# Norm broadcasts, the x of pass 2 and the halo row's x issued at other points of pass 1 in a decoder trunk on 8 cores

## The chip, the cores and the metric

The kernel runs on all 8 cores of one Trainium2 chip. Each core has TensorE (PE, matrix products), VectorE (DVE), ScalarE (ACT), GpSimd (POOL) and SyncE (SP), each with an instruction stream of its own; SP computes nothing here and only issues DMAs, POOL issues others between its own small operations. Both feed the same 16 DMA engines. The metric is the device time in microseconds (us) of the slowest core, as a median over runs.

## The reference

One layer: an input projection feeds sliding-window attention and a gated linear recurrence, whose outputs are gated, merged, projected and normalised; a gated feed-forward part with a short convolution follows. It runs on a prompt of 16384 tokens (plus 16 learned meta tokens) and on a sample group of 128 sequences of 8 tokens.

```
qa, ka, va, hq, hf, hi, hg, ga, gb = split_columns(x @ w_in_l)
o_attn, attn_state = attn_fn(...)            # window 128, sinks, meta tokens always visible
q, k, v, log_f = hgrn_gates(hq, hf, hi, lb)
o_hg, hg_state = hgrn_fn(q, k, v, log_f)     # recurrence, a 128x128 state per head
o_hg = rms_norm(o_hg.reshape(B, T, HG_VWIDTH), norm_g_l).astype(x.dtype) * jax.nn.silu(hg)
merged = jax.nn.sigmoid(ga) * o_attn + jax.nn.sigmoid(gb) * o_hg
x = layer_norm(DEEPNORM_ALPHA * x + merged @ w_out_l, ln1_g_l, ln1_b_l)
ffn_out, conv_state = conv_ffn(x, conv_buf, w_up_l, conv_w_l, conv_b_l, w_down_l)
x = layer_norm(DEEPNORM_ALPHA * x + ffn_out, ln2_g_l, ln2_b_l)
```

## The kernel before

Each core takes 2048 prompt tokens in four passes of 512 (st = 1 to 4). A shorter pass 0 before them works on the 512 tokens ahead of the core's share and on the core's 128 sample tokens. Two rows of 128 tokens are carried from pass 0 into later passes: the halo row (row 3 of pass 0, the tokens just ahead of the core's share) is finished in pass 1, the sample row (row 4) in pass 3. In those passes the gates are computed for five rows instead of four, the carried row first.

The order of the work is a list written out by hand (`ORDER`, made by `step_order`), pairs of a pass and a step. Every engine walks through the same list and takes the parts of each step that are its own, so the place of a step in the list sets its place in the stream of PE, ACT, DVE, POOL and SP alike. A stream is in order: an instruction that waits holds up all behind it. In the first part of a pass, `mixers`, a list of dense pieces (`dense`, projections on PE) is woven one for one with a list `back` of attention and recurrence pieces.

Weights come in 34 units of 1 MB in bf16 (`U_F` ... `U_DN`), through three slots `wbuf`. At the step ("unit", u) the unit after next is loaded into the slot that the unit before u has left; the load waits until PE has finished with that slot. In pass 0, and from U_GA on in pass 1, most units are read from the f32 input `W` by POOL (only POOL's DMAs convert; line 1562), and SP stores the bf16 copies to `Wb` (line 1717); later they are read from `Wb` by SP (line 1673). Five further units are converted by POOL straight from `W` to `Wb` (line 1605).

In pass 1 the units that matter here follow one another as U_Q, U_Q+1 (queries), U_HI, U_HI+1 (values of the recurrence), U_GA, U_GA+1, U_HG, U_GB, U_HG+1, U_GB+1 (gates, first or second half of the columns). U_HI and U_HI+1 are read by SP, those from U_GA on by POOL. The steps and tiles of the change:

- `load_norms` (SP, lines 1696 and 1698): five broadcasts of a 4 KB row to all 128 partitions, 512 KB each, into `normgb` and `lnp`. Their space holds parts of the sample attention before, so they wait for its end (`oaT`, `tr_s`). The first reader is the norm multiply of the first hg row.
- `load_x(st + 1)` (POOL, line 1565): the x of the next pass, 1 MB in `xTb`. In pass 1 it waits for `keep`, the stores that save the sample group's tiles to HBM.
- ("bringx", j) (POOL, line 1609): the x of the carried row, 256 KB, from `xk` into `E["xT"]`, which is the piece of `sp_kb` that holds the keys (`keT`) of heads 4 and 5. PE transposes these keys in the steps ("ket", 4) to ("ket", 7) (line 892), which stand in the first four elements of `back`. PE's step ("ga", half 0) of the carried row waits for bringx.
- ("hi", half, j) and the gate rows are eight matmuls of 128x512 each on line 664; scores are line 674 and 686, attention outputs 701 to 705, recurrence scores 722.

Of the kernel before, what the change touches and what calls it, by code (L numbers as in the profile page):

```python
# [20 lines left out]
NST = NSTM + 1  # L21
# [4 lines left out]
U_F, U_KV, U_Q, U_HI, U_HG, U_GB, U_GA, U_O, U_UP, U_DN = 0, 4, 5, 7, 9, 11, 13, 15, 17, 28  # L26
# [40 lines left out]
HOST = {3: 1, 4: 3}  # L67
# [5 lines left out]
def step_order():  # L73
    o = []

    def put(st, *steps):
        o.extend((st, s) for s in steps)

    def puts(pairs):
        o.extend(pairs)  # L80
# [43 lines left out]
    def state_slot(st, late=0):  # L124
        if st == SSTATE and slots:
            put(0, *[s + (late,) if s[0] == "sb" else s for s in slots.pop(0)])
# [43 lines left out]
    def mixers(st):  # L170
        ex = EXTRA.get(st)
        dense = []
        for half in range(2):
            dense += [[(st, ("unit", U_HI + half))] * (n == 0) + [(st, ("hi", half, j))] for n, j in enumerate(range(4))]
        rows = ([(0, ex)] if ex else []) + [(st, j) for j in range(4)]
        for kind, u, half in (("ga", U_GA, 0), ("ga", U_GA, 1), ("hg", U_HG, 0), ("gb", U_GB, 0), ("hg", U_HG, 1), ("gb", U_GB, 1)):
            dense += [[(st, ("unit", u + half))] * (n == 0) + [(s, (kind, half, j))] for n, (s, j) in enumerate(rows)]
        items = [(j, k) for j in range(4) for k in range(4)]
        back = []
        for n, (j, k) in enumerate(items):  # L180
            back.append([("meta", j)] * (k == 0) + [("sc", j, k)] + ([("av",) + items[n - 1]] if n else []))
        heads = [s for m in range(4) for s in ([("hga", m)], [("hgo", m), ("hgu", m)])]
        rest = back[8:] + [[("av",) + items[-1]]]
        back = back[:8] + [s for pair in zip(heads, rest) for s in pair] + rest[len(heads):]
        for n in range(4):
            back[n].append(("ket", 4 + n))
        if ex:
            back[3].append(("bringx", ex))
        if st == HOST[4] + 1:
            put(0, ("ln2s", 4), ("ln2m", 4), ("ln2", 4))  # L190
        back.insert(0, [])
        base = len(dense) - 4
        told = False
        for n in range(max(len(dense), len(back))):
            if st > 1 and n % 4 and n < 16:
                put(st - 1, (("ln2s", "ln2m", "ln2")[n % 4 - 1], n // 4))
            if n < len(dense):
                puts(dense[n])
            if told:
                state_slot(st)  # L200
            if n < len(back):
                put(st, *back[n])
                if ("hgo", 3) in back[n]:
                    told = True
                    if ex:
                        put(0, ("bring", ex))
                    if st == SSTATE:
                        put(0, ("sbk",))
            if n == base and ex:
                put(0, ("mrg", ex))  # L210
            if n in (base + 1, base + 3):
                put(st, ("mrg", (n - base) // 2))
# [118 lines left out]
    for st in range(1, NST):  # L331
        nxt = st + 1 if st + 1 < NST else 0
        mixers(st)
        merge(st, nxt)
        up(st)
        down(st, nxt)
# [63 lines left out]
def _build(values, bank_of, final):  # L400
# [48 lines left out]
    with contextlib.ExitStack() as es:  # L449
        G = Sigs(nc, es, values, final)  # L450
# [141 lines left out]
        def T(st):  # L592
            return P if st else Q
# [21 lines left out]
        def qcols(st):  # L615
            return (0, 512) if st else (384, 640)
# [933 lines left out]
        def pool_program():  # L1550
            pool = nc.gpsimd
# [12 lines left out]
            def load_x(st):  # L1564
                pool.dma_start(out=xTb[st % 2][:], in_=xT_d[st - 1]).then_inc(*G[f"xT{st % 2}"].dma(st))
# [13 lines left out]
            def step(st, s):  # L1579
                t, kind = T(st), s[0]  # L1580
                q0, q1 = qcols(st)
                if kind == "unit":
                    i = INDEX[st, s[1]]
                    if i in NEXT and UNITS[NEXT[i]] in CAST:
                        load(NEXT[i])
                    if st == 0 and s[1] == U_KV:
                        pool.dma_start(out=masks[:], in_=masks_d[:, :, :]).then_inc(*G["c_masks"].dma())
                    if st == 0 and s[1] == U_Q + 1:
                        load_x(1)
                    if st == 0 and s[1] == U_HI:  # L1590
                        load_cache(0)
                        load_cache(1)
                    if st and s[1] == U_HI and st + 1 < NST:
                        if st == 1:
                            pool.wait_ge(*G["keep"].at("ats"))
                        else:
                            pool.wait_ge(*G["mm_gate"].at(st - 1, "gb", 1, 3))
                        load_x(st + 1)
                    if (st, s) in CONVERT:
                        u = CONVERT[st, s]  # L1600
                        sig, key = W_DONE.get(UNITS[INDEX[st, s[1]] - 1], (G["v"], ()))
                        pool.wait_ge(*sig.at(*key))
                        for half in range(2):
                            cs = slice(2048 * half, 2048 * half + 2048)
                            pool.dma_start(out=Wb_d[u][:, cs], in_=W_d[u][:, cs]).then_inc(*G["wc"].dma(u, half))
                elif kind == "bringx":
                    j = s[1]
                    pool.wait_ge(*G["tr_ke"].at(HOST[j], 7))
                    pool.dma_start(out=E["xT"], in_=xk_d[j - 3]).then_inc(*G["bringx"].dma(j))
                elif kind == "lnb":  # L1610
                    h = s[1]
                    F, Q2 = t["F"][h % 4], t["Q2"][h % 4]
                    pool.wait_ge(*G["tq"].at(st, h))
                    qv = (Q2[:, :] if st else Q2[:, 0:128]).rearrange("p (m c t) -> p m c t", c=2, t=64)
                    if st == 0:
                        pool.tensor_copy(out=t["qs"][:, h, :], in_=Q2[:, 128:256])
                    pool.tensor_copy(out=t["qq"][:, h, :, :].rearrange("p m (a t) -> p m a t", t=64)[:, :, 0:3:2, :], in_=qv).then_inc(*G["q_d"].up(st, h))  # L1617
                    pool.wait_ge(*G["K"].at(st, h))
                    pool.tensor_copy(out=t["k_dT"][:, h, :], in_=F[:, q0:q1]).then_inc(*G["k_d"].up(st, h))
                elif kind == "hgo":  # L1620
                    m = s[1]
                    n = XTN[st, m]
                    pool.wait_ge(*G["ssq"].at(st, m))
                    pool.tensor_scalar(out=rsd[m if st else 4][:], in0=ssq[n % 2][:, 0:1], scalar1=4.0 / 1024.0, scalar2=16.0 * RMS_EPS, op0=ALU.mult, op1=ALU.add).then_inc(*G["rsd0"].up(st, m))
                    pool.wait_ge(*G["rsd0"].at(st, m))
                    pool.tensor_tensor(out=rsd[m if st else 4][:], in0=rsd[m if st else 4][:], in1=nhalf[:], op=ALU.pow).then_inc(*G["rsd"].up(st, m))
                elif kind == "sbp":
                    q = s[1]
                    if q == 0:
                        pool.wait_ge(*G["sbk"].at("ats"))  # L1630
                    else:
                        pool.wait_ge(*G["mm_sU"].at(q - 1, 1))
                    pool.tensor_scalar(out=kem, in0=ke4, scalar1=rowmask[:, q:q + 1], scalar2=None, op0=ALU.mult).then_inc(*G["kem"].up(q))  # L1633
                elif kind == "ln2":
                    j = s[1]
                    n = XTN[st, j] % 2
                    pool.wait_ge(*G["ln_mv"].at(kind, st, j))
                    rsqrt(rs[n][:], mv[n][:, 1:2], LN_EPS, "ln_rs", kind, st, j)
# [13 lines left out]
            for st, s in ORDER:  # L1652
                step(st, s)


        def sp_program():
# [52 lines left out]
            def step(st, s):  # L1709
                t, kind = T(st), s[0]  # L1710
                if kind == "unit":
                    u = s[1]
# [7 lines left out]
                    if st == 0 and u == U_HI + 1:  # L1720
# [1 line left out]
                        sp.dma_start(out=metakv_d[:, :], in_=km32).then_inc(*G["o_metakv"].dma())  # L1722
                        sp.wait_ge(*G["kv32"].at(0, 4))
                        sp.dma_start(out=kvs_d[:, :], in_=kv32[:]).then_inc(*G["o_new"].dma())
                    if st == 1 and u == U_Q:
                        sp.wait_ge(*G["o_metakv"].at())
                        sp.wait_ge(*G["oaT"].at(1))
                        sp.wait_ge(*G["tr_s"].at())
                        load_norms()
# [26 lines left out]
                elif kind == "bring":  # L1756
                    j = s[1]
# [44 lines left out]
                elif kind == "ln2":  # L1802
                    j = s[1]
# [11 lines left out]
            for st, s in ORDER:  # L1815
                step(st, s)
# [122 lines left out]
```

## Time and profile before

| | us |
|---|---|
| median of 3 runs | 1488.49 |
| lowest and highest of them | 1487.57, 1619.89 |
| the profiled execution | 1486.65 |
| its span (core 1, the slowest) | 1485.6 |
| the shortest span of a core in it (core 6) | 1468.2 |

The profiled execution's time is the span of its slowest core and about 1 us around it. PE is busy 1264.9 us of the span (85%), DVE 973.8 (66%), ACT 761.6 (51%), POOL 187.9 (13%). The highest of the three runs is a disturbed one and is left out of what is compared; the median is that of an undisturbed run. Times on the trace's axis are us from the start of the span. One call of a view covers one core.

### The profile page before, as it was taken

Reading aid. Unit: us, or ns where it says so; the run is one execution under the profiler, and the core shown is the slowest. Engines: PE = TensorE matmul, PEld = TensorE weight load, DVE = VectorE, ACT = ScalarE, POOL = GpSimd, SP = SyncE. Lnnn points to the kernel's source line nnn. Section 1 sums busy time; section 2 is a strip of 40 time slices with the busy share of each in tenths; the row PEclk is TensorE's granted clock in tenths of the full one; section 3 lists DMA queues with packets and bytes.
Section 4 is the critical chain, followed back from the end, with each engine's and each line's share of the span. In section 5 each row is a group of like instructions: output and inputs, shape, how many; then the busy total and the mean of one; then the engine's idle time right before and its main releaser. Section 6 shows DMA issues by size and latency. Waiting matters only on the chain.

```text
span 1485.6 us, 27039 instructions; the slowest of 8 cores (1468.2 to 1485.6 us)
## 1 busy us (share of the span) xinstructions
PE 1264.9 (85%) x8436; PEld 628.7 (42%) x8436; DVE 973.8 (66%) x1954; ACT 761.6 (51%) x1346; POOL 187.9 (13%) x236
## 2 busy tenths in 40 slices
PE   1878676997899999978898998988999998977996
PEld 0544333444444444434443444443555444433442
DVE  0655653477566666776688677677686675786745
ACT  1565544743755337637554557637665336734530
POOL 1230211000000220020342220000000220000001
PEclk9899798999999999999999999999999998987998
DMA  9999699576478995273787553433333339232442
GB/s 156 230 186 221 121 185 224 146 181 177 148 201 218 222 228 172 91 235 130 243 252 213 184 159 119 144 120 119 140 115 138 132 116 239 90 130 106 163 143 114
DMA packets 60093, 247.01 MB, mean 166 GB/s; under 512 B 6050, under 2 KB 22562, under 8 KB 36978
## 3 DMA queue, kind: packets, MB, share of 16 engines
q1 hardware_dynamic: 52338, 200.87, 41.2%
q0 software_dynamic: 7616, 44.40, 19.4%
q8 instruction: 73, 1.20, 0.3%
q14 instruction: 66, 0.54, 0.1%
HBM read 237.86 MB, written 60.97 MB: 201 GB/s over the span
## 4 chain that ended last, share of the span: by engine, by line
PE 57%; DVE 14%; DMA 10%; issue 8%; ACT 8%; POOL 1%; DVEq 1%; SPq 1%; ACTq 0%; POOLq 0%
PE pb L657 29%; PE pb L664 15%; PE pb L983 7%; DMA sb_wbuf<-Wb 4%; DMA sb_wbuf<-W 2%; DMA sb_rowmask<-rowmask 2%; DVE sb_stat L1255 1%; DMA sp_kb<-xk 1%; DVE sb_S L1403 1%; PE pb L674 1%; ACT L1184 1%; PE pb L701 1%; DVE sp_x L1450 1%; ACT sb_tg L1094 1%; DVE sp_rg L1448 1%
## 5 line engine op out<-in xcount | busy, mean ns | idle before, releaser
L657 PE MATMUL pb<-sp_ke,sb_wbuf 128*128 128x512 bf16 x1408 | 319.1, 381 | 4.6 <-ACT sp_ke L1197 1.4
L657 PEld LDWEIGHTS pb<-sp_ke,sb_wbuf 128*128 128x128 bf16 x1408 | 133.9, 98 | 154.8 <-issue 8.9
L664 PE MATMUL pb<-sb_wbuf,sb_xTb 128*128 128x512 bf16 (+1 forms) x576 | 133.6, 383 | 13.7 <-DMA sb_wbuf<-Wb 8.2
L664 PE MATMUL pb<-sb_wbuf,sp_xTb 128*128 128x512 bf16 (+1 forms) x576 | 134.8, 382 | 10.4 <-DVE sp_bufA L1460 7.2
L1217 ACT ACTIVATE sp_rg<-pb 128x512 f32<-128x512 f32 x88 | 52.6, 598 | 134.9 <-PE pb L657 125.5
L1094 ACT ACTIVATE sb_tg<-pb 128x512 f32<-128x512 f32 x108 | 64.3, 595 | 96.4 <-PE pb L664 92.8
L664 PE MATMUL pb<-sb_wbuf,sp_kb 128*128 128x512 bf16 x352 | 91.7, 409 | 24.6 <-DMA sp_kb<-xk 11.2
L983 PE MATMUL pb<-sb_wbuf,sb_xe 128*128 128x512 bf16 x448 | 102.7, 388 | 8.0 <-DMA sb_wbuf<-W 6.4
L1365 DVE TENSOR_TENSOR sb_xe<-sb_xe,sb_masks 128x512 bf16<-128x512 bf16 x136 | 55.2, 422 | 81.4 <-ACT sb_xe L1125 78.8
L657 PE MATMUL pb<-sb_xTb,sb_wbuf 128*128 128x512 bf16 x384 | 90.2, 387 | 4.9 <-ACT sp_bufA L1137 1.5
L664 PEld LDWEIGHTS pb<-sb_wbuf,sb_xTb 128*128 128x128 bf16 x576 | 55.4, 102 | 72.2 <-issue 20.0
L1499 DVE SCALAR_TENSOR_TENSOR sp_rg<-sp_rg,sb_cw 128x512 f32<-128x512 f32 (+1 forms) x110 | 74.6, 678 | 16.6 <-ACT sp_rg L1220 13.4
L657 PE MATMUL pb<-sp_xTb,sb_wbuf 128*128 128x512 bf16 x352 | 80.2, 379 | 4.2 <-ACT sb_v_st L1074 2.6
L1501 DVE SCALAR_TENSOR_TENSOR sp_rg<-sp_rg,sb_cw 128x512 f32<-128x512 f32 (+1 forms) x110 | 76.1, 692 | 11.5
L664 PEld LDWEIGHTS pb<-sb_wbuf,sp_xTb 128*128 128x128 bf16 x576 | 53.9, 100 | 67.2 <-issue 16.5
L1125 ACT ACTIVATE sb_xe<-pb 128x512 bf16<-128x512 f32 x136 | 73.5, 598 | 0.0
L983 PEld LDWEIGHTS pb<-sb_wbuf,sb_xe 128*128 128x128 bf16 x448 | 44.5, 100 | 64.2 <-issue 14.4
L1617 POOL CAST sp_bufA<-sp_gt 128x512 bf16<-128x512 f32 x32 | 27.6, 861 | 340.8 <-DVE sp_gt L1309 340.8
L1220 ACT ACTIVATE sp_rg<-pb,sb_cb,sb_cw 128x512 f32<-128x512 f32 x88 | 68.0, 773 | 0.0
L1633 POOL TENSOR_SCALAR sp_bufA<-sp_bufA,sb_rowmask 128x1024 bf16<-128x1024 bf16 x16 | 49.1, 3066 | 125.2 <-PE pb L835 115.0
L664 PEld LDWEIGHTS pb<-sb_wbuf,sp_kb 128*128 128x128 bf16 x352 | 34.6, 104 | 68.2 <-issue 38.4
L657 PE MATMUL pb<-ss_xTw,sb_wbuf 128*128 128x256 bf16 (+1 forms) x224 | 33.5, 314 | 33.2 <-DMA sb_wbuf<-W 22.1
(281 smaller groups left out, 2224.1 us busy)
## 6 DMA issues: line engine op xcount, KB each, us to landing
sb_wbuf<-Wb SPq DMA_DIRECT2D x113, 1024.0 KB, 5.1
sb_wbuf<-W POOLq DMA_DIRECT2D x27, 1024.0 KB, 13.3
Wb<-sb_wbuf SPq DMA_DIRECT2D x27, 1024.0 KB, 11.5
sb_xe<-xtok SPq DMA_DIRECT2D x34, 256.0 KB, 5.0
y<-sp_x SPq DMA_DIRECT2D x16, 512.0 KB, 3.1
Wb<-W POOLq DMA_DIRECT2D x10, 512.0 KB, 14.6
sp_bufA<-s SPq DMA_DIRECT2D x10, 512.0 KB, 5.8
hs<-sp_bufA SPq DMA_DIRECT2D x10, 512.0 KB, 4.3
```

The lines of the kernel that those rows point to most:

```text
L657: ins = pe.matmul(pb[b][:, 0:n], lhsT=w[:, k, c4 * 128:(c4 + 1) * 128], rhs=rhs(k), start=(k == 0), stop=(k == 7))
L664: ins = pe.matmul(pb[b][0:m, a:512], lhsT=lhs(k), rhs=w[:, k, a:512], start=(k == 0), stop=(k == 7))
L983: ins = pe.matmul(pb[b][:, :], lhsT=t["hT"][m][:, jr:jr + 128], rhs=w[U_DN + 3 * chh + kg][:, kq, :], start=(m == 0), stop=(m == NFF - 1))
L1094: act.activation(out=tg[n % 2][:], in_=pb[bank(kind, st, half, j)][:, :], func=AF.Tanh, scale=0.5).then_inc(*G["tg"].up(st, kind, half, j))
L1125: act.activation(out=eT[n % 3][:, h2, :], in_=pb[bank("sc", st, j, k, h2)][:, :], func=AF.Exp).then_inc(*G["eT"].up(st, j, k, h2))
L1217: act.activation(out=t["uc"][m % 2][:, 2:514], in_=pb[b][:, :], func=AF.Copy).then_inc(*G["uc"].up(st, m))
L1220: act.activation(out=t["ct"][m % 2][:], in_=pb[b][:, :], func=AF.Identity, scale=cw[:, m, 2:3], bias=cb[:, m:m + 1]).then_inc(*G["ct"].up( ...
L1365: ins = dve.tensor_tensor(out=e, in0=e, in1=masks[:, mi:mi + 2, :].unsqueeze(2).broadcast_to([128, 2, 2, 128]), op=ALU.mult)
L1499: dve.scalar_tensor_tensor(out=co, in0=u1, scalar=cw[:, m, 1:2], in1=co, op0=ALU.mult, op1=ALU.add).then_inc(*G["conv1"].up(st, m))
L1501: dve.scalar_tensor_tensor(out=co, in0=u0, scalar=cw[:, m, 0:1], in1=co, op0=ALU.mult, op1=ALU.add).then_inc(*G["conv"].up(st, m))
L1617: pool.tensor_copy(out=t["qq"][:, h, :, :].rearrange("p m (a t) -> p m a t", t=64)[:, :, 0:3:2, :], in_=qv).then_inc(*G["q_d"].up(st, h))
L1633: pool.tensor_scalar(out=kem, in0=ke4, scalar1=rowmask[:, q:q + 1], scalar2=None, op0=ALU.mult).then_inc(*G["kem"].up(q))
```

## The change

Three steps get other places, and one wait gets another value.

1. ("bringx", ex) stands with ("ket", 5) in `back`, where it stood with ("ket", 7). It now waits for the transposes of head 5 (`tr_ke`, 5), which are the last to read its space, where it waited for head 7. This holds in pass 1 and in pass 3.
2. The x of pass 2 is issued at the step ("unit", U_HG) of pass 1 instead of ("unit", U_HI).
3. The norm broadcasts are issued at ("unit", U_HI) of pass 1 instead of ("unit", U_Q).

```
         for n in range(4):
             back[n].append(("ket", 4 + n))
         if ex:
-            back[3].append(("bringx", ex))
+            back[1].append(("bringx", ex))
...
-                    if st and s[1] == U_HI and st + 1 < NST:
+                    if st and s[1] == (U_HG if st == 1 else U_HI) and st + 1 < NST:
                         if st == 1:
                             pool.wait_ge(*G["keep"].at("ats"))
...
                 elif kind == "bringx":
                     j = s[1]
-                    pool.wait_ge(*G["tr_ke"].at(HOST[j], 7))
+                    pool.wait_ge(*G["tr_ke"].at(HOST[j], 5))
                     pool.dma_start(out=E["xT"], in_=xk_d[j - 3]).then_inc(*G["bringx"].dma(j))
...
-                    if st == 1 and u == U_Q:
+                    if st == 1 and u == U_HI:
                         sp.wait_ge(*G["o_metakv"].at())
                         sp.wait_ge(*G["oaT"].at(1))
                         sp.wait_ge(*G["tr_s"].at())
                         load_norms()
```

The rows on PE, ACT and DVE are the same in both kernels. On SP, in pass 1 behind the stores of the sample group's tiles, `sb_wbuf2` is the load of U_HI, `sb_wbuf0` that of U_HI+1, and the two `Wb16` rows are the stores of U_GA and U_GA+1:

```order
 L1755 DMA ks<-sb_ATs0 128x1024 [waits s_ATs]
 L1673 DMA sb_wbuf2<-Wb16 128x4096 [waits s_mm_hq,s_wst3]
+L1673 DMA sb_wbuf0<-Wb16 128x4096 [waits s_mm_q,s_wst0]
 L1696 DMA sb_normgb<-normg 128x1024 [waits s_o_metakv,s_oaT,s_tr_s]
 L1698 DMA sb_lnp<-lnp 128x1024 x4
-L1673 DMA sb_wbuf0<-Wb16 128x4096 [waits s_mm_q,s_wst0]
 L1717 DMA Wb16<-sb_wbuf1 128x4096 [waits s_w1]
 L1717 DMA Wb16<-sb_wbuf2 128x4096 [waits s_w2]
```

The load of U_HI+1 now stands ahead of the five broadcasts. On POOL, in pass 1 from the last cast of the keys on; `sb_wbuf1` is U_GA, `sb_wbuf2` U_GA+1, `sb_wbuf0` U_HG:

```order
 L1619 CAST sp_bufA<-sp_gt 128x512 [waits s_K]
 L1562 DMA sb_wbuf1<-W 128x4096 [waits s_mm_q]
-L1565 DMA sp_xTb0<-xT 128x4096 [waits s_keep]
+L1609 DMA sp_kb<-xk 128x1024 [waits s_tr_ke]
 L1562 DMA sb_wbuf2<-W 128x4096 [waits s_mm_hi]
-L1609 DMA sp_kb<-xk 128x1024 [waits s_tr_ke]
 L1562 DMA sb_wbuf0<-W 128x4096 [waits s_mm_hi]
 L1624 TENSOR_SCALAR sb_rsd0<-sb_ssq1 128x1 [waits s_ssq]
```

Between the load of U_GA and that of U_GA+1 stood the x of pass 2, and now stands the halo row's x; the x of pass 2 stands further on, behind the load of U_HG+1. On POOL in pass 3, behind the x of pass 4, where the first pair of small operations belongs to the second norm of row 0 of pass 2:

```order
 L1565 DMA sp_xTb0<-xT 128x4096 [waits s_mm_gate]
-L1575 TENSOR_SCALAR sb_rs1<-sb_mv1 128x1 [waits s_ln_mv]
-L1577 TENSOR_TENSOR sb_rs1<-sb_rs1,sb_nhalf 128x1 [waits s_ln_rs0]
 L1609 DMA sp_kb<-xk 128x1024 [waits s_tr_ke]
+L1575 TENSOR_SCALAR sb_rs1<-sb_mv1 128x1 [waits s_ln_mv]
+L1577 TENSOR_TENSOR sb_rs1<-sb_rs1,sb_nhalf 128x1 [waits s_ln_rs0]
```

The sample row's x, with its wait for the transposes of head 5, now stands ahead of that pair.

## Rows read from the trace of the kernel before

**Rows 1.** The page's first line.

```profile
span 1485.6 us, 27039 instructions; the slowest of 8 cores (1468.2 to 1485.6 us)
```

**Rows 2.** Waits of PE, 190 to 330 us, core 1: us in total, times, longest.

```profile
PE pb L664 <- DMA sp_kb<-xk: 11.2, 1, 11.2
PE pb L664 <- DMA sb_wbuf<-Wb: 8.2, 1, 8.2
```

**Rows 3.** The same view of core 0, then of core 3.

```profile
PE pb L664 <- DMA sp_kb<-xk: 12.1, 1, 12.1
...
PE pb L664 <- DMA sb_wbuf<-Wb: 28.9, 2, 15.8
```

**Rows 4.** Timeline of PE in pass 1, core 1: start, us, instruction, idle before.

```profile
223.42 5.30 PE L664 MATMUL pb<-sb_wbuf,sb_xTb 128*128 128x512 bf16 x16 [8.23 <-DMA sb_wbuf<-Wb]
...
258.39 3.57 PE L664 MATMUL pb<-sb_wbuf,sp_kb 128*128 128x512 bf16 x8 [11.20 <-DMA sp_kb<-xk]
...
266.24 1.90 PE L664 MATMUL pb<-sb_wbuf,sb_xTb 128*128 128x512 bf16 x8
...
276.28 1.90 PE L664 MATMUL pb<-sb_wbuf,sp_kb 128*128 128x512 bf16 x8
```

**Rows 5.** The chain that ended last, in order of time, core 1: start, us.

```profile
239.32 18.83 DMA sp_kb<-xk
...
316.18 15.66 PE pb L664 x72
...
958.40 15.66 PE pb L664 x72
```

**Rows 6.** Timeline of POOL in pass 1, core 1.

```profile
228.03 0.56 POOL L1562 DMA_DIRECT2D sb_wbuf<-W  x1
228.59 0.54 POOL L1565 DMA_DIRECT2D sp_xTb<-xT  x1
235.13 0.53 POOL L1562 DMA_DIRECT2D sb_wbuf<-W  x1 [6.01 <-PE pb L664]
239.32 0.53 POOL L1609 DMA_DIRECT2D sp_kb<-xk  x1 [3.66 <-PE pb L892]
...
291.24 0.60 POOL L1562 DMA_DIRECT2D sb_wbuf<-W  x1 [2.75 <-PE pb L664]
```

**Rows 7.** Timeline of SP's queue, core 1: the load of U_HI+1.

```profile
211.19 1.85 SPq L1673 DMA_DIRECT2D sb_wbuf<-Wb  x1
```

**Rows 8.** DMA issues: U_HI, U_HI+1, U_GA, U_GA+1, xk; last number us to landing.

```profile
sb_wbuf<-Wb SPq DMA_DIRECT2D x1, 1024.0 KB, 26.9
...
sb_wbuf<-Wb SPq DMA_DIRECT2D x1, 1024.0 KB, 23.5
...
sb_wbuf<-W POOLq DMA_DIRECT2D x1, 1024.0 KB, 12.2
...
sb_wbuf<-W POOLq DMA_DIRECT2D x1, 1024.0 KB, 20.7
...
sp_kb<-xk POOLq DMA_DIRECT2D x1, 256.0 KB, 18.8
```

**Rows 9.** Busy time 215 to 224: PE, PEld, DVE, ACT, POOL, PEclk, DMA share, GB/s.

```profile
215.00:224.00 9.00, 0.77 (x3) 0.29 (x3) 7.76 (x14) 4.43 (x9) 3.42 (x4) 0.78 0.96 280
```

**Rows 10.** Timeline of PE in pass 3, core 1.

```profile
884.90 0.40 PE L892 MATMUL pb<-sb_ident,sp_kb 128*128 128x128 bf16 x4
...
899.55 1.90 PE L664 MATMUL pb<-sb_wbuf,sp_kb 128*128 128x512 bf16 x8
...
904.69 1.90 PE L664 MATMUL pb<-sb_wbuf,sb_xTb 128*128 128x512 bf16 x8
...
908.65 0.29 PE L686 MATMUL pb<-sp_bufA,sb_kT_meta 64*32 64x256 bf16 x4 [1.80 <-DVE sb_ATs L1389]
```

**Rows 11.** Timelines of POOL, then of DVE, in pass 3, core 1.

```profile
883.45 0.67 POOL L1577 TENSOR_TENSOR sb_rs<-sb_rs,sb_nhalf 128x1 f32<-128x1 f32 x1
...
886.99 1.28 DVE L1271 SCALAR_TENSOR_TENSOR sp_x<-sp_x,sb_rs,sb_lnp 128x1024 f32<-128x1024 f32 x1
```

More of the change, by code:

```diff
@@ L187, in mixers @@
         if ex:
-            back[3].append(("bringx", ex))
+            back[1].append(("bringx", ex))
         if st == HOST[4] + 1:
@@ L1592, in step @@
                         load_cache(1)
-                    if st and s[1] == U_HI and st + 1 < NST:
+                    if st and s[1] == (U_HG if st == 1 else U_HI) and st + 1 < NST:
                         if st == 1:
@@ L1607, in step @@
                     j = s[1]
-                    pool.wait_ge(*G["tr_ke"].at(HOST[j], 7))
+                    pool.wait_ge(*G["tr_ke"].at(HOST[j], 5))
                     pool.dma_start(out=E["xT"], in_=xk_d[j - 3]).then_inc(*G["bringx"].dma(j))
@@ L1724, in step @@
                         sp.dma_start(out=kvs_d[:, :], in_=kv32[:]).then_inc(*G["o_new"].dma())
-                    if st == 1 and u == U_Q:
+                    if st == 1 and u == U_HI:
                         sp.wait_ge(*G["o_metakv"].at())
```

## The prediction

> **What bounds the kernel now.** I read the page first, for the span and the engines: the slowest core takes 1485.6 us [rows 1], and PE is the engine that the chain of waits runs through most. So the question for a change that only moves DMAs is where PE stands still for one. The view of waits, PE only, in the stretch of pass 1 that the diff touches, answers it: 11.2 us for the halo row's x and 8.2 us for a weight load [rows 2]. Core 0 has the same wait with 12.1 us; core 3 is the exception, it stood 28.9 us for two loads of SP (U_HI and U_HI+1), so that its halo x was there in time [rows 3]. The timeline of PE puts the two on the axis: PE starts U_HI at 223.42, after 8.23 us idle, and the halo row's ga at 258.39, after 11.20 us idle, so it was ready for it at 247.19 [rows 4]. The chain of waits has this second gap on it in full, as an 18.83 us transfer issued at 239.32 [rows 5]. The reader is to see that both waits are on the path, that only the second has a cause which the diff removes for certain, and that in pass 3 the same step has no wait at all (its ga row runs at 899.55 straight on [rows 10]).
>
> **The halo row's x, wait and place.** Before, POOL issued in this order: U_GA at 228.03, the x of pass 2 at 228.59, U_GA+1 at 235.13, the halo x at 239.32 [rows 6]. U_GA landed 12.2 us after issue, at 240.2; U_GA+1 after 20.7, at 255.8; the halo x after 18.8, at 258.1 [rows 8]. So the small transfer landed 2.3 us after the large one ahead of it on the same queue: it was held by what stood ahead, not by its own 256 KB. After the change only U_GA stands ahead. The wait for head 5 instead of head 7 frees it two pieces sooner: in pass 3, where nothing stands between, the transposes of head 5 run at 884.90, 14.65 us ahead of the ga row at 899.55 [rows 10], so here they run at 247.19 - 14.65 = 232.5, and the issue is at about 233. It then lands behind U_GA: 240.2 plus a quarter of U_GA's 12.2 us for a quarter of the bytes, 3.1, or 243.3 at the latest. PE wants it at 247.19. The whole wait goes: **11.20 us**.
>
> **The clock after it.** Behind the gap the first eight matmuls take 3.57 us, where the like take 1.90 [rows 4], so they ran at the lower of the clock's two levels. From the halo row's ga to the second ga row after it is 266.24 - 258.39 = 7.85 us in pass 1 and 904.69 - 899.55 = 5.14 us in pass 3, where no gap stands ahead [rows 4, 10]. The difference, **2.71 us**, goes too, since it is the gap that brings the clock down. Together 13.91 us.
>
> **What is late next.** U_GA+1 is wanted at 276.28 - 13.91 = 262.4 [rows 4]; it landed at 255.8 with the x of pass 2 ahead of it, and now has only the halo x ahead: no wait, and 6.6 us or more to spare. Its issue, at 235.13 before [rows 6], isn't held by the new wait ahead of it, since that is over at 233. ACT and DVE could be late instead, if they had used the 11 us to catch up. The bound is pass 3, which has the same five rows without a gap: from the halo row's ga to the 72 matmuls that close the gates is 958.40 - 899.55 = 58.85 us there, and 316.18 - 258.39 = 57.79, less the 2.71 of slow clock 55.08, here [rows 5, 10]. So up to 58.85 - 55.08 = 3.77 us may be given back, 1.80 of them a wait for DVE's masked scores [rows 10]. I take **0** of it: DVE in pass 3 also has the second norm of pass 2 in this stretch [rows 11], which pass 1 has not. The other end stays in the range.
>
> **The x of pass 2.** It moves behind U_HG+1, which was issued at 291.24 [rows 6]; with the gain that is 277.3, so the x goes out at about 278. Pass 2 reads it after the gates are done, 15.66 us after 316.18 - 13.91 = 302.3, at 318 at the earliest [rows 5]: 40 us for 1 MB that U_GA+1, with the engines full, needed 20.7 for [rows 8]. Cost 0, from the cover of nearly two such landings. What it frees is counted above.
>
> **The norm broadcasts.** SP issued them between U_HI and U_HI+1, and U_HI+1 at 211.19 [rows 7]. Their first reader comes after the second ga half, later than 262; issued at about 208 they have over 50 us. Cost 0. What they may give is a part of the 8.2 us at U_HI. U_HI landed at 223.2, 26.9 us after its issue, and U_HI+1 at 211.19 + 23.5 = 234.7, behind all five broadcasts [rows 7, 8]: the order of landing is the order of issue, so the broadcasts, issued after U_HI, seem to have cost it nothing. The other bound is by bytes: from 215 to 224 us the engines moved 280 GB/s x 9 us = 2.52 MB [rows 9], U_HI is 1.05 MB, so at most 1.47 MB of others could have run beside it, 5.2 us. I take **0**, the end that the landings speak for.
>
> The Trainium skill, DMA: Bandwidth & Descriptors, section Queues, rings and completion order, says that a DMA engine takes the descriptors of one queue in ring order and alternates between queues by packets. The trace agrees so far as it shows (U_HI+1 landed last, at 234.7). By that rule nothing behind U_HI on SP's queue can hold it, and the sum stays; by the bound from bytes it would be up to 5.2 us larger.
>
> **Pass 3.** The sample row's x goes out some 6 us sooner, and since nothing waited for it that is worth 0. But its new place adds a wait. POOL used to do the reciprocal root of row 0 of pass 2 at 883.45 to 884.1; now it stands behind a DMA that waits for head 5's transposes, which end at 884.90 + 0.40 = 885.3 [rows 10, 11]. With two small operations and an issue (0.6 us each) it is done at about 887.2. DVE read it at 886.99 [rows 11], so DVE is held some 0.3 us, and DVE is the engine that PE waits for at 908.65. Between 0 and 0.6, I take **0.3 us** lost.
>
> **Sum.** 11.20 + 2.71 - 0.30 = 13.61 us, on the profiled execution's 1486.65: 1473.0. The median of the runs shown stands 1.84 above that execution, so 1488.49 - 13.61 = **1474.9 us**. All cores gain, core 3 by its U_HI+1 load, which no longer stands behind 2.6 MB; the slowest stays core 1 or one near it.
>
> **Rivals.** (A) U_HI comes sooner as well. Up to 5.2 us by bytes, and 1.5 of slow clock behind the first gap (16 matmuls in 5.30 us against 2 x 1.90 [rows 4]), 6.7. PE would then be at the halo ga at 240.5, but its x lands at 243.3, since POOL's issue of U_GA at 228.03 doesn't move: 2.8 of it is waited off there. Gain 3.9 more, 1471.0. For it: the engines were full. Against it: the order of landing. (B) The wait moves. The broadcasts now run beside U_GA. If all five (2.62 MB, at 280 GB/s 9.4 us) passed ahead of it, U_GA would land at 249.6, the halo x at 252.7, and PE would wait 5.5 of the 11.2 us, with the slow clock behind it: gain 5.7 - 0.3, 1483.1. Against it: before, U_HI+1 and the last of the broadcasts ran beside U_GA too, since U_HI+1 landed only 5.5 us before it; the bytes ahead are the same, in another order. (C) Slower: the x of pass 2 is late. It decides from a landing at 318 + 13.6 = 331.6 on, 54 us after issue; each us beyond that is a us lost, so 60 us from issue to landing end at 1488.5 + 6 = 1494.5. For it: it is issued some 50 us later than before. Against it: the longest landing in these rows is U_HI's 26.9 us. (D) The change does not do what it says: the halo x, issued 6 us sooner, lands no sooner, because what held it is the other queue's traffic and not the x of pass 2. Then only the pass 3 loss is left, 1488.8. Against it are the 2.3 us between its landing and that of U_GA+1.
>
> **Chances.** Forecast 0.62, A 0.14, B 0.15, C 0.03, D 0.06. The forecast's own range is 1473 to 1479 (0 to 3.8 given back, 0 to 0.6 in pass 3). To hold 8 in 10 the range takes in A with 1 or 2 us for the scatter of runs, and most of B: 1469 to 1482. About 2%, 30 us, is what a measurement of this kernel can tell from no change, and no case reaches it: faster by over 2% needs more than both waits of pass 1 and the slow clock behind them, 0.02; slower 0.02; within 0.96.
>
> **What would show it.** In the changed profile: no wait of PE for the halo x on any core; its issue near 233 and landing near 243 on core 1; the ga row at 247 in 1.9 us; a wait of about 8 us at U_HI still there; U_HI+1 landing near 228; no wait for U_GA, U_GA+1 or at pass 2's first read of x; the point 316.18 at about 302.3; in pass 3 DVE's norm scaling 0.3 us later. I am wrong if the wait stands again at U_GA, if U_HI's wait shrinks by more than 2 us, or if waits for ACT or DVE grow between 247 and 302 by several us.

## The result, and the profile after

The changed kernel takes 1470.62 us in the median of 4 runs, the kernel before 1488.03 (4 runs on the same chip). The ratio is **0.9893, interval 0.9872 to 0.9914**: 1.07% or 15.9 us faster, 12.8 to 19.0 us by the interval. Ratios here and below compare undisturbed runs only. The forecast was 1474.9 us, 13.6 us of gain, in a range of 1469 to 1482; its 13.6 us lie inside the interval. The profiled execution took 1470.68 us; its slowest core is now core 6, where it was core 1:

```profile
span 1469.6 us, 26888 instructions; the slowest of 8 cores (1453.1 to 1469.6 us)
```

The waits of PE between 190 and 330 us, core 6 (us in total, times, longest):

```profile
PE pb L664 <- DMA sb_wbuf<-Wb: 7.9, 1, 7.9
PE pb L892 <- ACT sp_ke L1038: 3.1, 3, 1.2
```

Against [rows 2] one wait on a DMA is left, the one at U_HI; the wait for the halo row's x is gone, on all eight cores. The timeline of PE on core 6:

```profile
222.71 5.28 PE L664 MATMUL pb<-sb_wbuf,sb_xTb 128*128 128x512 bf16 x16 [7.91 <-DMA sb_wbuf<-Wb]
...
246.38 1.90 PE L664 MATMUL pb<-sb_wbuf,sp_kb 128*128 128x512 bf16 x7
...
262.24 1.90 PE L664 MATMUL pb<-sb_wbuf,sp_kb 128*128 128x512 bf16 x8
...
302.07 3.63 PE L664 MATMUL pb<-sb_wbuf,sb_xTb 128*128 128x512 bf16 x15
```

Set beside [rows 4] and the 316.18 of [rows 5]: PE starts U_HI 0.71 us sooner, reaches the halo row's ga at 246.38 instead of 258.39, so 11.30 us more are gone there, runs that row at the full clock (1.90 us for it, of whose eight matmuls seven are recorded, at a granted clock of 1.00), and is at the second half's ga row 15.86 us later, where it took 276.28 - 258.39 = 17.89. The sum to that point is 14.04 us, and it is still 14.04 us where PE starts the last rows of the gates, at 302.07 instead of 316.11. The two timelines are of different cores, the slowest of each execution. The mean of all eight cores says the same: from the moment when PE is ready for U_HI to its start of the halo row's ga it takes 43.5 us before and 30.7 us after, and the mean span falls from 1475.9 to 1461.7 us. The issue side, POOL then SP:

```profile
227.65 0.56 POOL L1562 DMA_DIRECT2D sb_wbuf<-W  x1
232.68 0.54 POOL L1609 DMA_DIRECT2D sp_kb<-xk  x1 [4.46 <-PE pb L892]
234.39 0.53 POOL L1562 DMA_DIRECT2D sb_wbuf<-W  x1 [1.18 <-PE pb L664]
...
277.81 0.54 POOL L1565 DMA_DIRECT2D sp_xTb<-xT  x1
```

```profile
195.97 12.38 SPq L1673 DMA_DIRECT2D sb_wbuf<-Wb  x2
208.56 0.33 SPq L1696 DMA_DIRECT2D sb_normgb<-normg  x1
```

And the landings on core 6 of U_HI, U_HI+1, U_GA, the halo x and the x of pass 2 (last number, us after issue):

```profile
sb_wbuf<-Wb SPq DMA_DIRECT2D x1, 1024.0 KB, 26.5
...
sb_wbuf<-Wb SPq DMA_DIRECT2D x1, 1024.0 KB, 17.5
...
sb_wbuf<-W POOLq DMA_DIRECT2D x1, 1024.0 KB, 11.9
...
sp_kb<-xk POOLq DMA_DIRECT2D x1, 256.0 KB, 8.2
...
sp_xTb<-xT POOLq DMA_DIRECT2D x1, 1024.0 KB, 14.6
```

The halo x went out at 232.68 and landed at 240.9, 1.3 us behind U_GA (239.6) and 5.5 us ahead of its use (on the eight cores it landed at 238.2 to 243.0); in [rows 8] it landed 18.8 us after an issue at 239.3. U_HI+1 landed near 225.5 (its issue is the second in the SP row, which ends at 208.35), where it was 234.7.

### The profile page after: what moved, and what is told of

Its sections match the earlier page's. It is cut to its first block, busy times and chain, and to the rows that moved or that the text cites. A ratio compares the mean times of both kernels' runs of the same rounds, so it can differ in the third digit from the quotient of the medians.

```text
span 1469.6 us, 26888 instructions; the slowest of 8 cores (1453.1 to 1469.6 us)
## 1 busy us (share of the span) xinstructions
PE 1250.5 (85%) x8285; PEld 627.5 (43%) x8436; DVE 974.2 (66%) x1954; ACT 761.1 (52%) x1346; POOL 187.0 (13%) x236
## 4 chain that ended last, share of the span: by engine, by line
PE 56%; DVE 14%; DMA 11%; issue 9%; ACT 8%; POOL 1%; DVEq 1%; SPq 0%; ACTq 0%; POOLq 0%
PE pb L657 28%; PE pb L664 15%; PE pb L983 6%; DMA sb_wbuf<-Wb 3%; DMA sb_wbuf<-W 2%; DMA sb_rowmask<-rowmask 2%; DVE sb_stat L1255 2%; DVE sb_S L1403 2%; DMA Wb<-sb_wbuf 2%; DMA ss_wbuf<-W 1%; PE pb L674 1%; DVE sp_x L1450 1%; ACT sb_tg L1094 1%; ACT L1184 1%; PE pb L701 1%
## 5 line engine op out<-in xcount | busy, mean ns | idle before, releaser
L657 PE MATMUL pb<-sp_ke,sb_wbuf 128*128 128x512 bf16 x1366 | 315.0, 380 | 7.3 <-ACT sp_ke L1197 1.8
L664 PE MATMUL pb<-sb_wbuf,sp_xTb 128*128 128x512 bf16 (+1 forms) x550 | 130.0, 381 | 11.9 <-DVE sp_bufA L1460 7.8
L664 PE MATMUL pb<-sb_wbuf,sb_xTb 128*128 128x512 bf16 (+1 forms) x554 | 127.9, 377 | 13.5 <-DMA sb_wbuf<-Wb 7.9
L664 PE MATMUL pb<-sb_wbuf,sp_kb 128*128 128x512 bf16 x336 | 85.7, 398 | 15.1 <-ACT sp_kb L1178 11.7
L664 PEld LDWEIGHTS pb<-sb_wbuf,sp_xTb 128*128 128x128 bf16 x576 | 53.8, 100 | 66.3 <-issue 15.8
L1288 DVE TENSOR_TENSOR_SCAN sp_rg<-sb_rmask,sp_rg 128x512 f32<-128x512 bf16 x32 | 38.5, 1220 | 35.1 <-ACT sp_rg L1028 35.1
```

What stands on the lines that cost most here:

```text
L657: ins = pe.matmul(pb[b][:, 0:n], lhsT=w[:, k, c4 * 128:(c4 + 1) * 128], rhs=rhs(k), start=(k == 0), stop=(k == 7))
L664: ins = pe.matmul(pb[b][0:m, a:512], lhsT=lhs(k), rhs=w[:, k, a:512], start=(k == 0), stop=(k == 7))
L1288: dve.tensor_tensor_scan(out=bb[:, :], data0=rmask[:, 0:640 if st == 0 else 512], data1=bb[:, :], initial=0.0, op0=ALU.mult, op1=ALU.add). ...
```

## The experiments

Twelve more runs were made, each beside the kernel before on its chip. The table has the ratio to it, the gain in us that follows from the ratio, and, from PE's timeline on each of the eight cores of the profiled run, the mean idle time of PE in us ahead of U_HI, U_HI+1 and the halo ga.

| kernel | ratio [interval] | gain us | U_HI | U_HI+1 | halo x |
|---|---|---|---|---|---|
| before | 1 | | 6.7 | 2.6 | 9.2 |
| the change | 0.9893 [0.9872, 0.9914] | 15.9 | 6.0 | 0 | 0 |
| halo x alone | 0.9977 [0.9957, 0.9996] | 3.4 | 6.8 | 1.9 | 2.0 |
| x of pass 2 alone | 0.9962 [0.9943, 0.9980] | 5.6 | 5.6 | 1.6 | 2.7 |
| norms alone | 1.0006 [0.9994, 1.0019] | -0.9 | 5.5 | 0 | 11.1 |
| both x | 0.9938 [0.9913, 0.9962] | 9.2 | 5.6 | 3.0 | 0 |
| the change again | 0.9905 [0.9883, 0.9926] | 14.1 | 5.9 | 0 | 0 |
| both x again | 0.9943 [0.9919, 0.9967] | 8.4 | 5.8 | 1.5 | 0 |
| halo x and norms | 0.9952 [0.9938, 0.9967] | 7.1 | 5.4 | 0 | 4.4 |
| x of pass 2 and norms | 0.9962 [0.9926, 0.9998] | 5.6 | 6.0 | 0 | 3.6 |
| change, norms later | 0.9893 [0.9865, 0.9921] | 15.8 | 5.6 | 0 | 0 |
| change, stores behind U_HI | 0.9903 [0.9875, 0.9932] | 14.4 | 0 | 0 | 0 |
| change, conversions later | 1.0023 [1.0003, 1.0043] | -3.4 | 0 | 0 | 0 |

The rows with the norms later and with the stores behind U_HI rest on two runs each. The twelfth, with both the stores and the conversions moved, has no ratio and is given in the text.

**The halo row's x alone.**

```
-            back[3].append(("bringx", ex))
+            back[1].append(("bringx", ex))
...
-                    pool.wait_ge(*G["tr_ke"].at(HOST[j], 7))
+                    pool.wait_ge(*G["tr_ke"].at(HOST[j], 5))
```

> Only the first part: the halo row's x two pieces sooner, behind head 5's transposes; the x of pass 2 and the norm broadcasts stay where they were. If a transfer waits for what stands ahead of it on its own queue (theory 1), the halo x is issued near 233 and lands 2 to 3 us behind the x of pass 2, which landed at 247.9, so near 250: PE waits about 3 us where it waited 11.2, the slow clock behind the wait stays, and the gain is 8 us, 0.5%. If what held the halo x is the traffic of both queues together (theory 2), its place matters little, it lands 6 us sooner at most only because it is issued 6 us sooner, at 252, and the gain is 5 to 6 us.

The wait for it fell from 9.2 to 2.0 us, as by theory 1, but the time by 3.4 us only, less than either theory has it. Three cores wait 3.6 to 5.8 us at U_HI+1 now and not at all for the halo x, as core 3 did before [rows 3]. The waits of that stretch fell by 7.8 us in the mean of the cores of the profiled run; over the runs compared the mean of the eight spans fell by 5.2 us. Why the slowest core gained less than the mean is not shown.

**The x of pass 2 alone.**

```
-                    if st and s[1] == U_HI and st + 1 < NST:
+                    if st and s[1] == (U_HG if st == 1 else U_HI) and st + 1 < NST:
```

> Only the second part: the x of pass 2 issued at the unit U_HG. The halo x keeps its issue near 239 behind U_GA+1. Theory 1: U_GA+1 has one transfer of 1 MB less ahead (7.8 us of the 15.6 between the landings of U_GA and U_GA+1), lands near 248, the halo x near 250.5, PE waits about 3 us, gain 8 us. Theory 2, by which SP's traffic sets the pace: U_GA+1 and the halo x land 1 to 3 us sooner, gain 1 to 3 us.

The gain is 5.6 us, midway between the two theories; the wait fell to 2.7 us, as theory 1 has it. So what stood ahead of it on POOL's queue did hold the halo x.

**The norm broadcasts alone.**

```
-                    if st == 1 and u == U_Q:
+                    if st == 1 and u == U_HI:
```

> Only the third part: the norm broadcasts behind the load of U_HI+1. Theory 1: nothing issued behind U_HI on SP's queue held it, so the wait at U_HI stays as it is (mean of the 8 cores 6.8 us before), the wait for the halo x stays near 11, only waits at U_HI+1 (0 to 2.2 us on four cores, 15.8 on core 3) go, and the slowest core gains 0 to 1 us. Theory 2: the broadcasts ran beside U_HI; its wait falls by 3 to 5 us and the time by as much.

No gain, as theory 1 has it. But the columns tell why: the wait at U_HI+1 went (2.6 to 0), and that for the halo x grew by nearly as much (9.2 to 11.1). Most of both is core 3, where 15.8 us at U_HI+1 became 12.0 us for the halo x. On core 1:

```profile
PE pb L664 <- DMA sp_kb<-xk: 13.7, 1, 13.7
PE pb L664 <- DMA sb_wbuf<-Wb: 6.6, 1, 6.6
```

PE arrives sooner at a transfer whose landing has not moved (it starts the halo ga at 258.53, before at 258.39). What is gained ahead of it is waited off again.

**Both x.** Parts one and two of the diff, without the third.

> Parts one and two, the norm broadcasts left where they were. Theory 1: the whole gain of the change, 13.6 us by the prediction and near 16 as measured, within 2 us; no wait for the halo x; U_HI+1 lands near 234 as before. If the broadcasts' place was worth something (the 2 us that the change gave beyond the prediction's sum), it shows as 2 us or more missing here.

9.2 us of 13.6 to 16. No core waits for the halo x, and six of eight wait 2.1 to 7.0 us at U_HI+1. The prediction's zero for the broadcasts fails here.

**The whole change again**, and with it, on the same chip, both x again and the two remaining pairs (the hunks as above).

> The whole change once more, on the same chip as its pieces. After the first four runs the sum stands at -0.2% (halo x alone), -0.4% (x of pass 2 alone), 0 (norm broadcasts alone) and -0.6% (the two x together), while the whole gave -1.07% on another chip. Theory 3: three loads land one behind the other ahead of PE (U_HI, U_HI+1, the halo x), and a wait at the later one hides what is gained at the earlier one; with both x moved, the wait has gone over to U_HI+1 (2.1 to 7.0 us on six of eight cores), and only the broadcasts' place takes it away. Then the whole gives 13 to 16 us here too, 4 to 6 us more than the two x together. Theory 1 as predicted (the broadcasts' place is worth nothing): the whole and the two x together are within 2 us of each other on one chip.

> The two x moved, the broadcasts where they were, timed beside the whole change. Theory 3: 8 to 10 us faster than before, 4 to 6 us behind the whole. Theory 1: 13 to 16 us faster than before.

14.1 against 8.4 us: the broadcasts' place is worth 5.7 us once both x are moved, and 0 by itself. The sign is clear and the size is rough, as the two intervals overlap at their ends. The traces hold a part of it: from being ready for U_HI to the halo ga PE takes 32.7 us with both x and 30.4 us with the whole change, 2.3 us less in the mean of the cores (4.2 us in the first pair of runs), and over the runs compared the mean of the eight spans differs by 2.9 us. The rest is in which core is the slowest, and is not explained. Core 2 with both x shows the wait that takes the place. SP's queue, then PE:

```profile
193.64 0.32 SPq L1673 DMA_DIRECT2D sb_wbuf<-Wb  x1
194.18 0.55 SPq L1696 DMA_DIRECT2D sb_normgb<-normg  x1
194.78 2.32 SPq L1698 DMA_DIRECT2D sb_lnp<-lnp  x4
205.47 0.33 SPq L1673 DMA_DIRECT2D sb_wbuf<-Wb  x1
```

```profile
215.35 5.30 PE L664 MATMUL pb<-sb_wbuf,sb_xTb 128*128 128x512 bf16 x16 [3.10 <-DMA sb_wbuf<-Wb]
...
235.75 3.19 PE L664 MATMUL pb<-sb_wbuf,sb_xTb 128*128 128x512 bf16 x7 [4.17 <-DMA sb_wbuf<-Wb]
```

U_HI+1 stands behind the five broadcasts and lands 29.7 us after its issue, at 235.2, where PE has waited 4.17 us; behind it PE runs at the lower of its clock's two levels (granted clock 0.50; seven recorded matmuls in 3.19 us).

> The halo x and the broadcasts moved, the x of pass 2 still ahead of the halo x. Theory 3: U_HI+1 is in time, the halo x lands 2 to 3 us behind the x of pass 2 at about 250, a wait of 2 to 5 us stays there on most cores with the slow clock behind it, gain 7 to 10 us, which is more than the sum of the two alone (0.23% and 0). If the parts only add up: 3 to 4 us.

7.1 us, with 4.4 us of wait left for the halo x behind the x of pass 2: twice the 3.4 us of the halo x alone, at the low end of theory 3.

> The x of pass 2 and the broadcasts moved, the halo x still behind U_GA+1 and head 7's transposes. Theory 3: no wait at U_HI+1, a wait of 2 to 5 us for the halo x stays, gain 7 to 10 us, more than the sum of the two alone (0.38% and 0). If the parts only add up: 5 to 6 us.

5.6 us, what the x of pass 2 gives alone: by the time alone the parts only add up here. The interval (0.9926 to 0.9998) holds both cases, so this run does not decide; the waits (0 at U_HI+1, 3.6 us for the halo x) are those of theory 3.

**The broadcasts later still.**

```
-                    if st == 1 and u == U_HI:
+                    if st == 1 and u == U_GA + 1:
```

> The whole change, with the norm broadcasts later still, at the unit U_GA+1 of pass 1, behind the store of U_GA. If anything in the queue behind U_HI slows it (the bound from bytes, rival A), the wait at U_HI falls below its mean of 6.0 us. By the queue's order (theory 1 and 3) it stays at 5 to 7 us, U_HI+1 is in time, the halo x lands 0 to 3 us sooner than its 243, which no one waits for, and the time is that of the whole change within 2 us.

The wait at U_HI stays, 5.6 us. So the broadcasts behind U_HI in SP's queue did not hold it, and the 5.2 us that the bound from bytes allowed are not there. The time is that of the change.

**The stores behind U_HI.** The seven stores of the step "keep" are issued by SP at the unit U_Q of pass 1, behind the load of U_HI.

```
                         load(NEXT[i])
+                    if st == 1 and u == U_Q:
+                        keep()
```

> The whole change, and the seven stores that save the sample group's tiles (2 MB) issued right behind the load of U_HI instead of ahead of it. By the queue's order U_HI then lands about 10 us sooner (the stores took most of the time from 196 to 218), near 205 to 212, and its wait is gone. But ACT's first hi copy and the first recurrence scores wait for these stores, which land near 224 as before: PE can fill three banks with hi rows from 215 on and then waits 2 to 4 us. Net gain over the whole change 2 to 5 us. If the load is held by the conversions on POOL's queue instead, U_HI lands at most 3 us sooner, and the time stays or gets longer.

**The conversions later**, and both together.

```
-CONVERT = dict(zip([(1, ("unit", u)) for u in (U_F + 1, U_KV, U_F + 2, U_F + 3, U_Q)], CONVERTED))
+CONVERT = dict(zip([(1, ("unit", u)) for u in (U_F + 1, U_KV, U_F + 2, U_GB, U_HG + 1)], CONVERTED))
```

> The whole change, and the last two of the five conversions from W to Wb (2 MB written each as two halves of 512 KB, at 184 and 196 us before) moved to the units U_GB and U_HG+1 of pass 1, where the DMA engines are half idle. If the traffic on POOL's queue takes its share of the engines, SP's queue runs up to twice as fast from 184 to 215, U_HI lands 5 to 8 us sooner and its wait of 6 us mostly goes: gain over the whole change 4 to 8 us. If SP's queue is the limit by itself, the wait stays. A loss later is possible, since the first of these units is read at the end of pass 1: the transfers are 2 MB out of 40 us, so none is expected.

> Both at once. If each takes a part of the wait at U_HI, nothing is left of it and the stores land before ACT's first hi copy: 6 to 9 us less than the whole change. If the stores behind U_HI make ACT wait, this is no better than the conversions alone.

Either edit takes the wait at U_HI away on all cores, and neither gains on the change. With the stores behind it, U_HI's load takes 13.1 us on core 1 where it took 26.9 [rows 8], and the kernel gains 14.4 us on the kernel before. With the conversions later the load takes 7.0 us and the last store ahead of it 4.4 us (before 22.8), so the conversions on POOL's queue had held SP's whole queue, and the stores ahead held the load as well. Core 1 with the conversions later, the load and then PE's waits to 350 us:

```profile
sb_wbuf<-Wb SPq DMA_DIRECT2D x1, 1024.0 KB, 7.0
```

```profile
PE pb L657 <- DMA sb_wbuf<-Wb: 20.8, 1, 20.8
PE pb L701 <- DVE sb_xe L1365: 4.0, 2, 3.4
PE pb L674 <- ACT sb_xe L1125: 3.9, 1, 3.9
```

And the place of the last two in PE's timeline:

```profile
215.40 3.62 PE L664 MATMUL pb<-sb_wbuf,sb_xTb 128*128 128x512 bf16 x16
...
225.50 0.40 PE L674 MATMUL pb<-sp_bufA,sb_kT_st 64*128 64x256 bf16 x4 [3.87 <-ACT sb_xe L1125]
229.33 0.38 PE L701 MATMUL pb<-sb_v_st,sb_xe 128*128 128x65 bf16 x4 [3.44 <-DVE sb_xe L1365]
```

PE goes straight from the queries into U_HI at 215.4 and then stands for 3.87 + 3.44 = 7.31 us waiting for ACT and DVE, which are still busy with the decay terms of pass 1's last four heads. The same two waits (3.9 and 3.2) stand in the kernel with the stores behind, where I had expected ACT to wait for the stores; here the stores landed at about 200, so it isn't them. The wait at U_HI, 6.0 us in the mean, thus covers a lag of ACT and DVE that comes out as a wait as soon as it goes. The change itself shows it too: on core 1, where the wait at U_HI is 3.5 us and not 7 to 8, PE then stands 3.4 us for DVE; on cores 5 and 7 it is 4.0 and 4.4 us with 1.5 and 1.2 for DVE, on the other five 5.4 to 7.9 with 0.2 or less. From being ready for U_HI to the halo ga PE takes 31.4 and 31.3 us with these two edits and 30.7 us in the change, in the mean of the cores. The 20.8 us at the head of pass 2 are the price of the new place: there the conversions meet the loads of U_GB+1 and of the unit behind it, the stores of two units and the x of pass 2. The first unit of conversions goes out at 291.92, right behind the load of U_GB+1. POOL at the second, and then the chain of waits that ends in that wait:

```profile
306.44 0.62 POOL L1562 DMA_DIRECT2D sb_wbuf<-W  x1 [8.91 <-PE pb L664]
307.06 1.06 POOL L1605 DMA_DIRECT2D Wb<-W  x2
```

```profile
298.36 36.70 DMA Wb<-sb_wbuf
335.13 8.56 DMA sb_wbuf<-Wb
```

The store of a unit out of its slot, issued at 298.36, took 36.7 us; the load that PE wants, issued by SP, had to wait for it until 335.13, and PE went on at 343.93. In the second run of the change the store at this place took 11.7 us.

With both edits the two runs compared took 1484.07 and 1483.06 us, as slow as with the conversions alone; the wait of 14 to 20 us at pass 2 is in them too. I had expected 2 to 9 us of gain over the change from these; none came, first because of the lag of ACT and DVE and then because of the stores. No kernel here beats the change beyond its interval.

## Why the prediction was right, and where not

The time, the sign and the mechanism for the halo x came out. Step by step:

- **The halo x.** Issue at 233 forecast, 232.68 measured; landing at 243.3 at the latest, 240.9 measured (both on core 6; on core 1, the core of the forecast, 228.49 and 238.9); its wait, 11.20 us, gone (11.30 by the two timelines).
- **The clock.** 2.71 us forecast, 2.03 found (17.89 against 15.86 us between the two ga rows, which holds what ACT and DVE give back too).
- **What is late next.** No wait at U_GA+1 and none of the 3.77 us that pass 3 allowed: from 262.24 to 302.07 PE needs 39.83 us, from 276.28 to 316.11 before 39.83. But this step missed one load. It looked behind the halo x only; U_HI+1, ahead of it, had waits of 0.4 to 2.2 us on four cores and 15.8 on core 3, and a wait ahead of a later wait costs nothing as long as the later one stands. Even on core 1 U_HI+1 had landed at 234.7, 1 us before PE took it at 235.66. With both x moved this load costs 5.7 us of time.
- **The norm broadcasts.** Worth 0, the forecast says, from the order of landing. Their effect on U_HI is 0 within the scatter (waits of 5.6 to 6.8 us where they stand ahead of U_HI+1, of 5.4 to 6.0 behind it). Their effect on U_HI+1 was left out of the sum and put down to core 3 alone. This is the step that failed, and the total came out by luck: the two x alone give 8.4 to 9.2 us, not 13.6, and the third part, put at nothing, brings the rest. The 13.91 us read on core 1 may hold for that core, which had no wait at U_HI+1 in that execution, but the metric is the slowest of eight.
- **Pass 3.** POOL's wait for head 5 holds the norm of pass 2 as forecast, and DVE waits 0.45 us for it, but PE loses nothing: from the sample row's ga to the scores of line 686 that wait for DVE it takes 9.10 us before and after, where a loss of 0.3 us was forecast. POOL and DVE, then PE on core 6, beside [rows 10, 11]:

```profile
875.45 0.54 POOL L1609 DMA_DIRECT2D sp_kb<-xk  x1 [4.75 <-PE pb L892]
...
876.45 0.56 POOL L1577 TENSOR_TENSOR sb_rs<-sb_rs,sb_nhalf 128x1 f32<-128x1 f32 x1
...
877.13 1.28 DVE L1271 SCALAR_TENSOR_TENSOR sp_x<-sp_x,sb_rs,sb_lnp 128x1024 f32<-128x1024 f32 x1 [0.45 <-POOL sb_rs L1577]
```

```profile
889.18 1.90 PE L664 MATMUL pb<-sb_wbuf,sp_kb 128*128 128x512 bf16 x7
...
898.28 0.29 PE L686 MATMUL pb<-sp_bufA,sb_kT_meta 64*32 64x256 bf16 x4 [1.80 <-DVE sb_ATs L1389]
```

- **The rest.** 14.04 us are gained by 302.07; the profiled execution ended 15.97 us sooner, and the second comparison gave 14.1. The 1.9 us between come from behind that point, on another core than before, and which core is the slowest changes from run to run. They are not explained.
- **The rivals.** A (U_HI sooner) did not come: the mean wait there went from 6.7 to 6.0 us, though on core 1 alone it went from 8.2 to 3.5, more than the 2 us that the prediction named as a sign against it. Its arithmetic was off as well: with U_HI's wait gone ACT and DVE take 7.3 us, not the halo x 2.8. B did not come at U_GA, where it was placed; its idea, that the wait moves to the next load, came true one load ahead of it when the third part is left out. C had 25 us to spare: the x of pass 2 landed at 277.81 + 14.6 = 292.4. D is refuted by either x part alone: the wait for the halo x fell from 9.2 to 2.0 and to 2.7 us.

The runs agree with both halves of the rule cited from the Trainium skill (DMA: Bandwidth & Descriptors, Queues, rings and completion order). In order within a queue: U_HI's wait stays at 5.6 us when the broadcasts behind it move further back, and the wait at U_HI+1 goes when they no longer stand ahead of it. Turns between queues: with the conversions on POOL's queue SP's load took 26.9 us, without them 7.0. I had used the first half alone, and looked for U_HI's cause only in its own queue.

## What to carry to other kernels

List all loads that an engine needs one after the other around a wait, also those for which it waits little or not at all, and on every core; then work out again, with the later wait gone, whether each is in time. A gain at an earlier load is worth nothing while a later wait stands, so parts measured one by one (3.4, 5.6 and 0 us) need not add up to the whole (14 to 16 us). Before paying for the removal of a wait, look at what the other engines do in it: here 7.3 us of waiting for ACT and DVE lay under a DMA wait of 6 us. And look for a slow transfer's cause in the other queue, too.

## What the runs showed of the hardware

From 195 to 205 us, just ahead of U_HI, the windows of the change (core 6) and then of the kernel with the conversions later (core 1); the last two columns are the DMA share and GB/s:

```profile
195.00:205.00 10.00, 6.68 (x35) 3.20 (x34) 0.69 (x1) 3.94 (x7) 1.03 (x2) 0.83 1.10 127
```

```profile
195.00:205.00 10.00, 6.81 (x36) 3.22 (x35) 0.69 (x1) 3.63 (x7) 0.00 (x0) 0.83 0.64 209
```

- A 1 MB load on SP's queue, with 2 MB of stores ahead of it, landed 26.9 us after its issue with two units of conversions (four transfers of 512 KB from HBM to HBM) on POOL's queue, and 7.0 us without them; with the conversions there and the stores behind it, 13.1 us. With the conversions the share is higher, 1.10, and the rate lower, 127 GB/s: the share tells that the DMA engines are busy, not how much they move. (The profile lists a unit read from the f32 input with the 1024 KB that are written; if its rate counts so too, the f32 bytes read, twice as many, are not in it.)
- The halo x, 256 KB, landed 1.3 us behind the 1 MB transfer ahead of it in its queue, less than the 3.1 us that its share of bytes suggested.
